# Output and down projections of a decoder layer: squares from the accumulators, one-step residual, broadcast multiplier rows, conv state turned between parts

### Which function is being tuned?

```python
def rmsnorm(x, g):
    return x * lax.rsqrt(jnp.mean(x * x, axis=-1, keepdims=True) + NORM_EPS) * g

def conv_ffn(h, prev, w_up, conv_w, conv_b, w_down):
    u = h @ w_up
    buf = jnp.concatenate([prev.astype(u.dtype), u], axis=1)
    ...
    return (jax.nn.gelu(g) * a) @ w_down, buf[:, -(CONV_W - 1):]

def decoder_layer(...):
    ...
    x = x + gt_m * rmsnorm(mixed @ w_out, g_post_mix)     # w_out: 1024 x 1024
    h = rmsnorm(x, g_pre_ffn) * (1.0 + sc_f) + sh_f
    f, conv_new = conv_ffn(h, conv_prev, w_up, conv_w, conv_b, w_down)
    x = x + gt_f * rmsnorm(f, g_post_ffn)                 # w_down: 2816 x 1024
```

### Which lines change?

It touches `Ring`, `block_project` and the calls in `program`; `block_conv_state_out` goes away. Its five parts are these (in the diff, runs of removed lines are cut after the first; they stand in the kernel above):

- Squares are taken by ScalarE from the accumulator bank; VectorE then multiplies the bank by the multiplier row into `y`. The residual is one VectorE step, `x = y * inverse_rms + x`; GpSimd has no work in the block.
- The prompt's multiplier row comes to all 128 partitions by a broadcast transfer, no longer by four matmuls.
- The inner dimension is cut into parts of nearly one size (22 tiles: 4, 4, 4, 4, 3, 3). A weight part is loaded when the part two before it has been split, no longer when it has been multiplied.
- The first part is split tile by tile, so that the first matmul waits for one tile of weights and one of the left operand. ScalarE takes a root of one number at the block's start.
- The conv state is turned in the down projection, two groups of four transposes after each part of the first half, moved by VectorE and stored by SyncE.

```diff
@@ -159,6 +159,25 @@
         n = self.done + k + 1
         dve.wait_ge(self.cuts, n if turn is None else turn * per + n)
         dve.tensor_tensor(self.rounded[:, s, 1, :], raw, self.rounded[:, s, 0, :], ALU.subtract).then_inc(self.ready, 1)
+    def cut_by_tiles(self, act, k, ktiles, sem, beside, width=512):
+        s, raw = self.part(k)
+        act.wait_ge(self.loaded[s], 16 * (self.uses[s] + self.parts * (k // 2 + 1)))
+        for n in range(ktiles):
+            c = slice(width * n, width * (n + 1))
+            act.copy(self.rounded[:, s, 0, c], raw[:, c]).then_inc(sem if n < ktiles - 1 else self.cuts, 1)
+            beside(n)
+    def rest_by_tiles(self, dve, k, ktiles, cut, ready, beside, width=512):
+        s, raw = self.part(k)
+        for n in range(ktiles):
+            c = slice(width * n, width * (n + 1))
+            dve.wait_ge(*((cut, n + 1) if n < ktiles - 1 else (self.cuts, self.done + k + 1)))
+            dve.tensor_tensor(self.rounded[:, s, 1, c], raw[:, c], self.rounded[:, s, 0, c],
+                              ALU.subtract).then_inc(ready if n < ktiles - 1 else self.ready, 1)
+            beside(n)
     def await_ready(self, pe, k, turn=None, per=0):
         n = self.done + k + 1
@@ -2287,54 +2306,77 @@
+    a = s.args
     with ExitStack() as ctx:
         sb = lambda n, shape: ctx.enter_context(nc.sbuf_tensor(f"{name}_{n}", shape, F32))
         sem = lambda n: s.semaphore(f"{name}_{n}")
         y = sb("y", [P, TILES, D])
-        junk = sb("squares", [P, 2, 512])
+        junk = sb("squares", [P, 512])
         s.ring.room(nc, ctx, name)
         x_split = ctx.enter_context(nc.sbuf_tensor(name + "_split_lhs", [P, 2, 2, 4, TOK], F32R))
-        gt = sb("residual_multiplier", [DEC + 1, D])
-        prompt_row = sb("prompt_row", [DEC + 1, P])
+        gain = sb("residual_gain", [P, 2, D])
         ss = sb("square_sums", [P, TILES, 2])
         rs = sb("inverse_rms", [P, TILES])
-        lhs_cut, lhs_split, gt_in, x_in, row_set, spread, done, used, copied, squared, summed, rooted, scaled, added, out, step = [sem(n) for n in (
-            "lhs_cut", "lhs_split", "multiplier_in", "x_in", "row_set", "spread", "done", "used", "copied", "squared", "summed", "rooted", "scaled", "added", "out",
-            "step")]
+        spare = sb("root_of_one", [1, 1])
+        state = y_dst is not None
+        GROUPS = 2 * FT // 4
+        if state:
+            late_rows = sb("new_conv_state_rows", [NST + 2, 3 * 512])
+        first_cut, first_ready, lhs_cut, lhs_split, gain_in, x_in, done, used, copied, squared, summed, rooted, added, out, step = [sem(n) for n in (
+            "first_cut", "first_ready", "lhs_cut", "lhs_split", "gain_in", "x_in", "done", "used", "copied", "squared", "summed",
+            "rooted", "added", "out", "step")]
+        last_turned, last_moved, last_stored = [sem(n) for n in ("last_turned", "last_moved", "last_stored")]
         block = ctx.enter_context(nc.Block())
+        state_rows = lambda r, g: s.ring.tail[r, 512 * g:512 * (g + 1)] if g < 8 else late_rows[r, 512 * (g - 8):512 * (g - 7)]
         ktiles = max(k0 + n for _, k0, n in parts)
+        half = len(parts) // 2
         s.ring.begin(slot)
         @block.sync
         def _(sp):
-            for t in range(NT):
-                sp.dma_start(gt[t:DEC:NT, :], s.multiplier_rows[0:NB, which, :]).then_inc(gt_in, 16)
-            sp.dma_start(gt[DEC:DEC + 1, :], s.multiplier_rows[NB:CR, which, :]).then_inc(gt_in, 16)
             if x_src is not None:
                 for t in range(TILES):
                     sp.dma_start(s.x[0:rows(t), t, :], x_src(t)).then_inc(x_in, 16)
-            loads(sp, used)
+            loads(sp, used, 2, 3)
+            sp.dma_start(gain[:, 0, :], s.multiplier_rows[NB, which, :].partition_broadcast(P)).then_inc(gain_in, 16)
+            for t in range(NT):
+                sp.dma_start(gain[t:DEC:NT, 1, :], s.multiplier_rows[0:NB, which, :]).then_inc(gain_in, 16)
+            loads(sp, used, 3, None)
+            if state:
+                sp.wait_ge(last_moved, GROUPS)
+                for r, dst in ((slice(0, NST), a["s_conv"][0].rearrange("b r n -> (b r) n")), (slice(NST, NST + 2), a["p_conv"][0, 0])):
+                    sp.dma_start(dst[:, 0:8 * 512], s.ring.tail[r, 0:8 * 512]).then_inc(last_stored, 16)
+                    sp.dma_start(dst[:, 8 * 512:2 * DFF], late_rows[r, :]).then_inc(last_stored, 16)
             if y_dst is not None:
                 for t in range(TILES):
                     sp.wait_ge(added, t + 1)
                     sp.dma_start(y_dst(t), s.x[0:rows(t), t, :]).then_inc(out, 16)
+                sp.wait_ge(last_stored, 64)
                 sp.wait_ge(out, 16 * TILES)
         @block.tensor
         def _(pe):
-            pe.wait_ge(row_set, 1)
...
+            def turn_state(g):
+                if g >= 3:
+                    pe.wait_ge(last_moved, g - 2)
+                for f in range(4):
+                    last = pe.transpose(s.ps[0:NST + 2, 5 + g % 3, P * f:P * (f + 1)], s.after[:, 4 * g + f, :], s.ident[:])
+                last.then_inc(last_turned, 1)
             for n, (h, k0, nk) in enumerate(parts):
-                s.ring.await_ready(pe, n)
+                if n > 0:
+                    s.ring.await_ready(pe, n)
                 wh, wl = s.ring.split(n, 512)
                 for t in range(TILES):
                     if h == 1 and k0 == 0:
                         pe.wait_ge(copied, t + 1)
                     for k in range(nk):
                         if t == 0:
+                            if n == 0 and k < nk - 1:
+                                pe.wait_ge(first_ready, k + 1)
+                            elif n == 0:
+                                s.ring.await_ready(pe, 0)
                             pe.wait_ge(lhs_split, ktiles * h + k0 + k + 1)
                         xh, xl = x_split[:, n % 2, 0], x_split[:, n % 2, 1]
                         for term, (x, w) in enumerate(((xh, wh), (xh, wl), (xl, wh))):
@@ -2347,107 +2389,109 @@
                 if k0 + nk == ktiles:
                     pe.wait_ge(done, TILES * (h + 1))
                     pe.sem_inc(used, 1)
-        half = len(parts) // 2
...
+                if state:
+                    for g in range(2 * n, min(2 * n + 2, GROUPS)):
+                        turn_state(g)
         @block.scalar
         def _(act):
-            for n in range(half + 1):
...
+            def cut(n):
+                _, k0, nk = parts[n]
+                if n >= 2:
+                    act.wait_ge(used, n - 1)
+                if n == 0:
+                    s.ring.cut_by_tiles(act, 0, nk, first_cut, lambda k: act.copy(x_split[:, 0, 0, k, :], lhs[:, k, :]).then_inc(lhs_cut, 1))
+                else:
+                    s.ring.cut(act, n)
+                    cut_tiles(act, lhs[:, k0:k0 + nk, :], x_split[:, n % 2, 0], lhs_cut)
+            def square(m):
                 h, t = m // TILES, m % TILES
-                act.wait_ge(copied, m + 1)
...
+                act.wait_ge(done, m + 1)
+                if m >= 1:
+                    act.wait_ge(squared, m)
+                act.activation(junk[0:rows(t), :], s.ps[0:rows(t), t, :], ACT.Square,
                                accum_out=ss[0:rows(t), t, h:h + 1]).then_inc(squared, 1)
-                if h == 1:
-                    act.wait_ge(summed, t + 1)
-                    act.activation(rs[0:rows(t), t:t + 1], ss[0:rows(t), t, 0:1], ACT.Sqrt).then_inc(rooted, 1)
+            act.activation(spare[:], s.ident[0:1, 0:1], ACT.Sqrt)
+            for n in range(half):
+                cut(n)
+            square(0)
+            square(1)
+            cut(half)
+            for t in range(2, TILES):
+                square(t)
+            for n in range(half + 1, len(parts)):
+                cut(n)
+            act.wait_ge(summed, 1)
+            for t in range(TILES):
+                square(TILES + t)
+                act.wait_ge(squared, TILES + t + 1)
+                act.activation(rs[0:rows(t), t:t + 1], ss[0:rows(t), t, 1:2], ACT.Sqrt, bias=ss[0:rows(t), t, 0:1],
+                               scale=1.0 / D).then_inc(rooted, 1)
         @block.vector
         def _(dve):
             link = Chain(dve, step)
-            link(dve.memset(prompt_row[:], 0.0))
...
+            def rest(n):
+                h, k0, nk = parts[n]
+                if n == 0:
+                    def tile(k):
+                        dve.wait_ge(lhs_cut, k + 1)
+                        dve.tensor_tensor(x_split[:, 0, 1, k, :], lhs[:, k, :], x_split[:, 0, 0, k, :], ALU.subtract).then_inc(lhs_split, 1)
+                    s.ring.rest_by_tiles(dve, 0, nk, first_cut, first_ready, tile)
+                else:
+                    s.ring.rest(dve, n)
+                    rest_tiles(dve, lhs[:, k0:k0 + nk, :], x_split[:, n % 2, 0], x_split[:, n % 2, 1], lhs_cut, lhs_split, ktiles * h + k0)
+            def weigh(m):
                 h, t = m // TILES, m % TILES
```

(76 more changed lines are left out.)

### What does the profiler show before the change?

The page is one execution under the profiler, slowest core; times in us unless marked ns, Lnnn a source line. Parts: engine busy times, 40 slices in busy tenths (PEclk is TensorE's granted clock), DMA queues, the critical chain, the costliest instruction groups (busy, mean ns, idle before and its releaser), DMA issues. The chain is left out here.

```text
span 2231.3 us, 35777 instructions
## 1 busy us (share of the span) xinstructions
PE 2003.6 (90%) x13239; PEld 1450.1 (65%) x13239; DVE 811.1 (36%) x1898; ACT 656.8 (29%) x1446; POOL 127.8 (6%) x260
## 2 busy tenths in 40 slices
PE   5999978984999899999999999799986799996986
PEld 3775445442344755556777776699964799995764
DVE  2001144344021066753444444211125545554344
ACT  2112000121000267653434443211113355552232
POOL 0000000000000000002111110000002011110002
PEclk8999989995999589999999999799998799997998
DMA  8452111462520020005666653222231123321221
GB/s 295 166 183 95 38 44 39 150 227 94 160 95 32 13 80 2 1 27 184 190 194 201 196 182 106 67 76 76 77 117 58 39 81 88 94 77 47 67 76 68
DMA packets 189091, 228.63 MB, mean 102 GB/s; under 512 B 21591, under 2 KB 142364, under 8 KB 188691
## 3 DMA queue, kind: packets, MB, share of 16 engines
q1 hardware_dynamic: 180030, 197.88, 27.8%
q0 software_dynamic: 8960, 29.37, 4.2%
HBM read 211.68 MB, written 23.85 MB: 106 GB/s over the span
## 5 line engine op out<-in xcount | busy, mean ns | idle before, releaser
L199 PE MATMUL ps<-h_high,up_split_weights 128*128 128x272 f32 x1408 | 235.8, 290 | 6.5 <-DVE h_low L187 6.5
L199 PEld LDWEIGHTS ps<-h_high,up_split_weights 128*128 128x128 f32 x1408 | 199.7, 190 | 6.6 <-issue 6.6
L237 PE MATMUL ps<-weights,h_fm 128*128 128x512 f32 (+1 forms) x400 | 175.0, 598 | 9.5 <-DMA rope_table<-in_rope 9.5
L2341 PE MATMUL ps<-ffn_out_split_weights,ffn_out_split_lhs 128*128 128x512 f32 (+1 forms) x660 | 157.2, 401 | 5.6 <-DVE ffn_out_y L2397 5.6
L1462 PE MATMUL ps<-dc_segments_fm,cmp_w_sb 64*128 64x128 f32 x2048 | 147.1, 283 | 0.2 <-DVE dc_segments_fm L1501 0.2
L2341 PEld LDWEIGHTS ps<-ffn_out_split_weights,ffn_out_split_lhs 128*128 128x128 f32 (+1 forms) x660 | 116.3, 177 | 47.5 <-issue 7.6
L199 PE MATMUL ps<-h_low,up_split_weights 128*128 128x272 f32 x704 | 145.9, 289 | 0.0
L237 PEld LDWEIGHTS ps<-weights,h_fm 128*128 128x128 f32 (+1 forms) x400 | 69.4, 176 | 114.3 <-issue 104.7
L1462 PEld LDWEIGHTS ps<-dc_segments_fm,cmp_w_sb 64*128 64x128 f32 x2048 | 124.7, 187 | 21.0 <-issue 21.0
L1582 POOL DMA_DIRECT2D weights<-in_cache_cmp_kv x112 | 60.4, 539 | 1263.6 <-issue 1263.6
L598 PE MATMUL ps<-h_fm,weights 128*128 128x272 f32 x512 | 124.0, 402 | 1.6 <-ACTq L653 1.6
(11 more groups left out here) (448 smaller groups left out, 3080.9 us busy)
## 6 DMA issues: line engine op xcount, KB each, us to landing
slc_pages<-in_cache_slc_kv SPq DMA_DIRECT2D x256, 128.0 KB, 2.2
weights<-in_cache_cmp_kv POOLq DMA_DIRECT2D x112, 256.0 KB, 3.7
weights<-in_w_in SPq DMA_DIRECT2D x13, 2048.0 KB, 7.8
weights<-in_w_up SPq DMA_DIRECT2D x44, 512.0 KB, 4.6
ada_rest_weights<-in_w_ada SPq DMA_DIRECT2D x16, 1024.0 KB, 7.4
weights<-in_w_down SPq DMA_DIRECT2D x10, 1024.0 KB, 5.1
mlstm_fm_then_residual<-in_state_C SPq DMA_DIRECT2D x8, 1024.0 KB, 6.2
out_s_C<-c_new SPq DMA_DIRECT2D x8, 1024.0 KB, 8.6
```

Of the source, the lines that this page charges most:

```text
L199: last = pe.matmul(out(half), a[:, k, c0:c0 + P], b[:, k, half * HALF:(half + 1) * HALF], start=k == 0 and n == 0, stop=k == KT - 1 and n ...
L237: last = pe.matmul(ps[0:rows(t), (at + t) % 5, 0:width], lhs[:, k, cols(t)], w[:, k, c0:c0 + width], start=k == 0, stop=k == ktiles - 1)
L2341: last = pe.matmul(s.ps[0:rows(t), t, :], x[:, k, cols(t)], w[:, k, :], start=k0 + k == 0 and term == 0, stop=k0 + k == ktiles - 1 and ter ...
```

### How fast was the old version?

| what | us |
|---|---|
| median of 3 runs (2232.35 to 2234.95) | 2232.92 |
| the profiled execution's own time | 2232.96 |
| its span in the trace | 2231.3 |
| TensorE busy in the span | 2003.6 |
| VectorE, ScalarE, GpSimd busy | 811.1, 656.8, 127.8 |
| 660 matmuls of the down projection, by records | 157.2 |
| 240 matmuls of the output projection, by records | 57.8 |
| one split of a weight part: ScalarE copy, VectorE subtraction | 1.90, 2.29 |
| four left tiles: ScalarE copies, VectorE subtractions | 2.28, 2.62 |
| one half tile (128x512): VectorE copy out, ScalarE square | 0.68, 0.63 |
| read of the sum after a square, root, reciprocal | 0.19, 0.20, 0.16 |
| one tile of 128x1024: VectorE scaling, GpSimd addition | 1.28, 2.34 |
| load of ScalarE's table for the root, before the first root | 1.28 |
| the output projection's block begins; its first product | 1644.85; 1653.24 |

### What happened to the run time?

The kernel now needs 2.5% less time.

The changed kernel took 2178.66 us, median of 4 executions (2167.55 to 2187.21), beside 2233.54 us before: ratio 0.9752, 95% interval 0.9725 to 0.978. Of its 54.9 us the change itself makes about 50, by the traced executions. The rest goes with TensorE's clock in an earlier stage, which differs between executions (the first experiment).

A forecast was written before the change was run, and what follows sets the result against it. TensorE was taken as the bound within both projections, its products unshortened, so gains come from where it stands still: 12 + 5 + 14 + 9 + 3 = 43 us, giving 2190 us, between 2179 and 2202.

The forecast's parts named there:

- Behind the last product of the down projection: Down projection's end: of the 21.2 us behind the last product only 7 us stay, saving 14 us.
- The same step in the output projection: Output projection's end: next block begins 13.8 us after the last product; without store 5 should remain, 9 saved.
- The conv state's block: Before the down projection: block goes away, its transposes stay in TensorE's queue at an estimated 5.5 us, formerly 7.4.
- The start: Down projection's first token tile: goes at VectorE's pace, 1.4 us for each inner tile, about 3 us lost.
- The start of the down projection: From the state block's first transpose to the first product, 22.9 us before: about 12 us saved.
- The start of the output projection: Output projection's start, 8.4 us before: gets about 3 us shorter.
- Between the halves: Down projection: TensorE's 5.6 us wait, from the short two-tile part, nearly vanishes with even parts and earlier loads: 5 us.
- The sum: Whole kernel: savings of 12 + 5 + 14 + 9 + 3 = 43 us, so 2190 us.
- the five terms of 12, 5, 14, 9 and 3 us: Savings at down projection's start, between its halves, behind its last product, at output projection's end and at its start.
- The way to a slower kernel: Splitting a part starts only when the part before is finished: 14 transitions give 68 us back, some 2258 us; slower: 3%.

The follow-up runs named there:

- the first experiment: Changed kernel and kernel before run again, nothing edited: changed kernel 2185.7 us, ratio 0.9788; kernel before 2234.51 us, ratio 0.9997.

### Why the prediction had most causes right and the sum too small

The change makes the kernel faster because TensorE, whose products the change does not shorten, stands still less at the edges of the two projections. From the start of the output projection to the end the kernel takes 536.0 us instead of 586.2, mean of two traced executions each. The single largest cause is the chain behind the last products: with it put back alone that stretch was 19.0 us longer. With the conv state put back into its own block it was 9.6 us longer; with the first part split whole and the multiplier rows spread by matmuls again 7.8 us; with the short last part and the later weight loads put back 3.7 us. Together 40.1 of 50 us. The other 10 were put back by none of these runs alone. By place they are about 4.5 us between the halves, 3 behind the last products, where the even parts and the earlier table load stayed, and 2.5 at the two starts; what makes them is read from timelines, not isolated.

Forecast were 2190 us, 2179 to 2202. The first four executions gave 2178.66 us, just below the range; five more of the same kernel gave 2185.7, inside it. Point by point:

- **Behind the last product of the down projection, 14 us forecast: right.** 21.2 us became 6.6. All but two residual steps run under the products, as reckoned: they start 2.1 us apart, the pace at which TensorE finishes the token tiles of a three-tile part. The same step in the output projection, 9 us forecast, measured 9.3 (13.8 to 4.5).
- **The conv state's block: right.** The forecast took the block away and left 5.5 us for its transposes among the products. They now take 5.0; with the block of 14.7 us put back the stretch was 9.6 us longer.
- **The start: the step that failed.** The forecast charged about 3 us because the first token tile would go at VectorE's pace, 1.4 us for each inner tile. Nothing was lost there. In both kernels the first products begin at a granted clock of 0.50 (1.2 GHz), behind TensorE's idle time, and from the second on start 427 ns apart, whether the tiles come one by one or are all ready; from the first product to the 13th it is 5.3 us before and 5.0 after. VectorE's 1.24 us for an inner tile lie just under the 1.28 us of three such products. Stretches of 1 us in the down projection (busy time of PE, PEld, DVE, ACT and POOL, then the granted clock), kernel before:

```profile
2052.00:2053.00 1.00, 1.00 (x4) 0.72 (x3) 0.00 (x0) 0.00 (x0) 0.00 (x0) 0.50 0.00 0
2053.00:2054.00 1.00, 1.00 (x6) 0.83 (x5) 0.00 (x0) 0.00 (x0) 0.00 (x0) 0.92 0.00 0
```

and kernel after, where the first product starts at 1999.02 us:

```profile
2002.00:2003.00 1.00, 1.00 (x4) 0.67 (x3) 0.59 (x1) 1.00 (x2) 0.00 (x0) 0.50 0.00 0
2003.00:2004.00 1.00, 1.00 (x4) 0.82 (x3) 0.91 (x1) 1.00 (x3) 0.00 (x0) 0.60 0.65 117
```

The start of the down projection gave 15.6 us where 12 were entered: the first product comes 19.4 us earlier, 4.4 us of transposes stand among the first half's products, and those took 0.5 us less. Even the forecast's own terms (22.9 us from the state block's first transpose to the first product, less 3.7 for the table and the first splits, 3 for VectorE's pace and 5.5 for the transposes) add up to only 10.7. The start of the output projection gave 4.3 where 3 were reckoned.
- **Between the halves: right size, the reason only in part.** 5.6 us of wait became none, as forecast. The reason given was the short two-tile part and the load behind it, and in the old kernel that load did stand in the chain that TensorE waited for. But with both put back alone the wait was 1.6 us: in the new order VectorE empties the first banks before it splits the next part, and no longer after. Behind the wait the old kernel also lost 1.3 us that the forecast lacked: in the 14 us after it the granted clock was 0.89, and 1.00 in the kernel after; the second half took 77.9 us and takes 76.6.
- **The sum.** By the traces the five terms of 12, 5, 14, 9 and 3 us measured 15.6, 6.4 (with that 1.3, less 0.5 for the last transposes), 14.6, 9.3 and 4.3, together 50.2 against 43. This error of 7 us alone leaves the time at about 2183 us, inside the range.
- **What put the first result outside.** The sum has no term for the stages ahead of the output projection; it takes their time as unchanged and gives no reason. It is not: in the first traced execution the output projection began 15.0 us earlier than before the change, in the next one 0.2 us earlier, with nothing edited. A compression stage ran at 2.4 GHz in one (its 128 matmuls a median of 272 ns) and at 1.2 GHz in the other (417 ns). The kernel before has shown 2219 to 2238 us in later series, too, against 2232 to 2235 in the first. On which side of 2179 the median of four fell was chance: it is the middle of 2172.45 and 2184.87, and over all nine executions of the changed kernel the median is 2184.87.
- **The way to a slower kernel did not come.** Feared was that splitting a part would wait for the part before it to be finished. It does wait for a buffer, that of the part two before it, but between two parts of the kernel after only the transposes stand.

### What carries over to other kernels?

Price a change at the edge of a stage by stretches that begin where its first instruction stands; ends of whole programs carry the clock of every stage ahead, here 15 us, nearly a third of the gain. Where an engine paces the first tiles of a stage, ask at which clock TensorE would run them anyhow: a pace that only covers slow products costs nothing, as here. And look at the order within an engine's queue as well as at sizes and loads: a bank copy that stands behind a whole split makes TensorE wait for both.

### What did the runs show of the hardware?

**The clock of one stage differs between executions of one program.** In the kernel before TensorE was granted 0.82 from 717 to 730 us, then stood 1.7 us, then had transposes; the clock was at 0.50 from 730 to 790 us, although TensorE was busy in all of 740 to 750:

```profile
740.00:750.00 10.00, 10.00 (x83) 7.63 (x81) 0.00 (x0) 4.33 (x14) 0.00 (x0) 0.50 0.00 0
```

In the eight traces of this case, with the same code there, it was at 0.50 in all of 730 to 790 us in six; in the other two, both of changed kernels, it came up to 1.00 at about 738 and 761 us. Why it comes up in some executions stays open. The Trainium skill, page "TensorE: Matmul & The Clock Gate", section "What's actually happening", calls the number of slow matmuls at a kernel's start run-variable for one and the same kernel. The traces agree that the slow stretch differs between executions of one program, here in the middle of a kernel and by 15.0 us.

**A small VectorE addition waits for GpSimd's.** Before the change the sum of two columns of squares, 128x1, took 0.16 us in the down projection's first tile and 1.05 to 1.07 in the four others, which ran beside an addition of GpSimd's. Timeline of the kernel before:

```profile
2206.03 0.16 DVE L2400 TENSOR_TENSOR ffn_out_square_sums<-ffn_out_square_sums 128x1 f32<-128x1 f32 x1 [0.79 <-ACT ffn_out_squares L2377]
...
2213.50 2.34 POOL L2416 TENSOR_TENSOR mlstm_fm_then_residual<-mlstm_fm_then_residual,ffn_out_y 128x1024 f32<-128x1024 f32 x1 [2.03 <-DVE ffn_out_y L2408]
...
2214.81 1.05 DVE L2400 TENSOR_TENSOR ffn_out_square_sums<-ffn_out_square_sums 128x1 f32<-128x1 f32 x1 [0.79 <-ACT ffn_out_squares L2377]
```

GpSimd's addition ends at 2215.84 us, VectorE's small one at 2215.86. The copy out of an accumulator that began before it, at 2213.34, took its usual 0.68 us. About 0.9 us for each tile after the first were lost so, in the old chain and again where it was put back (1.05 to 1.11 us). The Trainium skill, page "GPSIMD Engine Reference", section "1. Specifications", says that GpSimd shares its access to the on-chip memory with VectorE and contends with VectorE instructions that have two inputs there. These rows agree for an addition with two such inputs.
